# Reordering the projected tiles, the head squares and roots, and the state-output sums of the front stage

**Trace summary.** How to read it: one execution, slowest core, us unless ns; L and a number is a source line. 1 busy time by engine, 2 the same in 40 slices (tenths; PEclk the granted TensorE clock), 3 DMA queues, 4 the chain that set the end, 5 groups by cost and what they waited for, 6 DMA issues and landing times.

```text
span 1709.4 us, 15368 instructions
## 1 busy us (share of the span) xinstructions
PE 1457.1 (85%) x4529; PEld 645.5 (38%) x4529; DVE 1033.6 (60%) x2628; ACT 679.2 (40%) x1984; POOL 681.5 (40%) x751
## 2 busy tenths in 40 slices
PE   7877698999898989889888979797989797888887
PEld 3644474322343333333333334343333333333322
DVE  7445514447758485767666675747484757576654
ACT  3544531224344343434344343434343434343433
POOL 1384000235454443444444445353444444443531
PEclk9988889999898999899999999999999999999999
DMA  8318145599999999999999999999999999999996
GB/s 297 104 44 172 63 167 206 213 380 388 421 422 421 421 422 422 421 422 421 422 421 422 422 422 420 421 422 414 419 413 422 409 424 416 422 416 421 404 422 272
DMA packets 94772, 618.40 MB, mean 362 GB/s; under 512 B 11424, under 2 KB 17648, under 8 KB 24064
## 3 DMA queue, kind: packets, MB, share of 16 engines
q0 software_dynamic: 79184, 573.37, 81.3%
q1 hardware_dynamic: 15504, 44.05, 7.9%
HBM read 612.55 MB, written 5.69 MB: 362 GB/s over the span
## 4 chain that ended last, share of the span: by engine, by line
PE 36%; DMA 30%; DVE 16%; ACT 3%; issue 1%; SPq 0%; POOL 0%; ACTq 0%; POOLq 0%
PE sb_peer_acc L1681 27%; DMA sb_peer_UV<-peer_uv,sb_peer_expert 16%; DMA sb_kept_V<-peer_uv,sb_peer_expert 12%; PE sb_peer_pq L1601 4%; DVE sb_peer_UV L1483 4%; DVE sb_kept_V L1483 2%; PE sb_peer_acc L1620 2%; DMA sb_rows_wq<-wq 2%; ACT sb_peer_dg L1558 2%; DVE sb_peer_hot L1436 1%; DVE sb_peer_f L1439 1%; DVE sb_peer_idx L1379 1%; DVE sb_peer_idx L1387 1%; DVE sb_peer_left L1380 1%; PE sb_peer_psc L1620 1%
## 5 line engine op out<-in xcount | busy, mean ns | idle before, releaser
L1681 PE MATMUL sb_peer_acc<-sb_peer_UV,sb_peer_dg 128*128 128x512 f32 (+1 forms) x1312 | 648.1, 631 | 117.1 <-ACT sb_peer_dg L1558 116.1
L1342 POOL DMA_INDIRECT sb_peer_UV<-peer_uv,sb_peer_expert x328 | 362.6, 1106 | 606.3 <-PE sb_peer_acc L1681 442.3
L1483 DVE CUSTOM_DVE_ANT_0 sb_peer_UV<-sb_peer_UV,sb_rows_xn 128x1024 f32<-128x1024 f32 x328 | 397.6, 1225 | 273.4 <-DMA sb_peer_UV<-peer_uv,sb_peer_expert 272.7
L1681 PE MATMUL sb_peer_acc<-sb_kept_V,sb_peer_dg 128*128 128x512 f32 (+1 forms) x864 | 422.9, 626 | 71.4 <-ACT sb_peer_dg L1558 70.9
L1681 PEld LDWEIGHTS sb_peer_acc<-sb_peer_UV,sb_peer_dg 128*128 128x128 f32 (+1 forms) x1312 | 242.0, 194 | 490.8 <-issue 245.8
L1548 ACT ACTIVATE sb_peer_ga<-sb_peer_a 128x1 f32<-128x1 f32 x544 | 109.8, 202 | 697.6 <-DVE sb_peer_a L1483 687.0
L1342 POOL DMA_INDIRECT sb_kept_V<-peer_uv,sb_peer_expert x216 | 245.0, 1134 | 314.1 <-PE sb_peer_acc L1681 275.3
L1483 DVE CUSTOM_DVE_ANT_0 sb_kept_V<-sb_kept_V,sb_rows_xn 128x1024 f32<-128x1024 f32 x216 | 262.1, 1225 | 178.1 <-DMA sb_kept_V<-peer_uv,sb_peer_expert 177.9
L1681 PEld LDWEIGHTS sb_peer_acc<-sb_kept_V,sb_peer_dg 128*128 128x128 f32 (+1 forms) x864 | 159.8, 194 | 313.1 <-issue 162.5
L1558 ACT ACTIVATE sb_peer_dg<-sb_kept_ident,sb_peer_wt 128x128 f32<-128x128 f32 (+1 forms) x544 | 215.9, 397 | 72.8 <-PE sb_peer_acc L1681 24.7
L1552 ACT ACTIVATE sb_peer_wt<-sb_peer_ga,sb_peer_gate 128x1 f32<-128x1 f32 x544 | 160.2, 294 | 18.7
(11 more groups left out here) (257 smaller groups left out, 1011.0 us busy)
## 6 DMA issues: line engine op xcount, KB each, us to landing
sb_peer_UV<-peer_uv,sb_peer_expert POOLq DMA_INDIRECT x328, 19.5
sb_kept_V<-w_out SPq DMA_DIRECT2D x1, 4096.0 KB, 13.2
sb_kept_V<-peer_uv,sb_peer_expert POOLq DMA_INDIRECT x216, 19.5
sb_rows_wq<-w_in SPq DMA_DIRECT2D x1, 3072.0 KB, 19.3
sb_rows_wq<-xT SPq DMA_DIRECT2D x8, 272.0 KB, 7.1
sb_rows_wq<-w_in SPq DMA_DIRECT2D x8, 256.0 KB, 7.4
sb_rows_wq<-w_mem SPq DMA_DIRECT2D x1, 2048.0 KB, 8.1
sb_rows_wq<-kpad SPq DMA_DIRECT2D x8, 256.0 KB, 9.8
```

What stands on the lines that cost most here:

```text
L1342: pool.indirect_dma_start(slot(n).rearrange("p e c -> p (e c)"), None, d["peer_uv"], bass.IndirectOffsetOnAxis(ap=expert[:, at, s % QS:s % ...
L1483: dve.tensor_tensor_reduce(u, u, K.xn[:, order[k], :], 1.0, 0.0, ALU.mult, ALU.add, a[:, n % RW:n % RW + 1]).then_inc(s_dot, 1)
L1681: mm = pe.matmul(acc[k % 2][:r, c, :], dg[:, n % RD, 0:r], slot(n)[:, 1, c * 512:(c + 1) * 512], start=(s == 0), stop=(s == count[k] - 1))
```

**Old kernel.**

| | before |
|---|---|
| median of 3 runs | 1710.07 us |
| the profiled execution, its own time | 1711.23 us |
| its span in the trace | 1709.4 us |
| TensorE busy | 1457.1 us (85%) |
| VectorE busy | 1033.6 us (60%) |
| ScalarE busy | 679.2 us (40%) |
| GpSimd busy | 681.5 us (40%) |
| DMA, mean over the span | 362 GB/s |
| front stage: last instruction starts | 237.11 us |

**Task.**

```python
xn = rms_norm(x, norm1_g)
u, q, k, v, qm = jnp.split(xn @ w_in, SPLITS, axis=-1)
o_ssm, s_re, s_im = s5_mixer(u, ...)            # complex state scan, then GELU and a gate
q = rope(rms_norm(q, swa_q_norm), pos); k = rope(rms_norm(k, swa_k_norm), pos)
o_swa = swa_prompt(q, k, v, sinks)              # window 128, with sinks; samples use a cache
mk, mv = memory_kv(mem, mem_norm_g, w_mem_kv, mem_k_norm)   # 256 memory tokens, prompt only
o_mem = memory_attention(rms_norm(qm, mem_q_norm), mk, mv)
x = x + concatenate([o_ssm, o_swa, o_mem]) @ w_out
x = x + peer_ffn(rms_norm(x, norm2_g), ...)     # top-k experts, rows gathered from a table
```

**Change tried.** The tiles are projected in the order 0, 1, 2, 5, 6, 3, 4 instead of 0, 1, 5, 6, 2, 3, 4, and the attention units are put in an order that follows it. On VectorE the squares of the heads become a function of their own, which stands before the maxima of an earlier unit. On ScalarE the root (`head_std`) stands before the exps of its round. On TensorE the four `y_sums` stand between attention units from the last projection on, and `y_out` on ScalarE with them. The semaphore of the cached keys and values is split in two, one for the window caches and one for the memory caches (this part of the diff is left out below). No operation is added or taken away.

```diff
 def front(nc, d, K):
-    JOBS = [0, 1, 5, 6, 2, 3, 4]
+    JOBS = [0, 1, 2, 5, 6, 3, 4]
     NJOB = NT + 2
     at = {j: q for q, j in enumerate(JOBS)}
     rows = ROWS + [P, P]
     QU, QZ = UW // 4, ZW // 4
-    units = [("win", 0), ("win", 1), ("mem", 0), ("mem", 1), ("win", 2), ("mem", 2), ("win", 3), ("mem", 3), ("swin", 4), ("smem", 4)]
+    units = [("win", 0), ("win", 1), ("win", 2), ("mem", 0), ("mem", 1), ("mem", 2), ("win", 3), ("swin", 4), ("smem", 4), ("mem", 3)]
+    last = (0, 1, 2, 4, 4, 4, 5, 6, 6, 5)
     NU = len(units)
-    turns = [("T", 0), ("T", 1), ("A", 0), ("T", 2), ("A", 1), ("T", 3), ("T", 4), ("A", 2), ("T", 5), ("A", 3), ("T", 6)]
-    turns += [("A", n) for n in range(4, NU)]
+    turns = [("T", 0), ("T", 1)] + [t for n in range(5) for t in (("A", n), ("T", n + 2))]
+    turns += [("A", n) for n in range(5, NU)]
     turned = {what: n for n, what in enumerate(turns)}
     with Stage(nc, "front") as S:
...
                     act.activation(V[:, :, gs[0]:gs[0] + k, :].rearrange("p r g j -> p g r j"),
                                    pp[:, vbank[n], 0:k * 2 * NC].rearrange("p (g r j) -> p g r j", r=2, j=NC),
                                    ACT.Copy).then_inc(s_ve, 1)
+                head_std(0)
                 for n in range(8):
                     act.wait_ge(s_kt, n + 1)
                     act.activation(ke.rearrange("p (a m e) x -> p a e m x", m=4, e=2)[:, n // 2, n % 2, :, :],
                                    pp[0:C, kbank[n], :].rearrange("p (g j) -> p g j", j=P), ACT.Copy).then_inc(s_ke, 1)
-                head_std(0)
                 heads_out(1)
                 heads_turned_out(0)
...
                 heads_out(2)
                 heads_turned_out(1)
+                head_std(2)
                 exps(0)
-                head_std(2)
                 heads_out(3)
                 probs_turned_out(0)
+                head_std(3)
                 values_out(0)
                 heads_turned_out(2)
                 exps(1)
-                head_std(3)
                 heads_out(4)
                 probs_turned_out(1)
+                head_std(4)
+                values_out(1)
                 heads_turned_out(3)
-                values_out(1)
                 exps(2)
-                head_std(4)
                 heads_out(5)
+                probs_turned_out(2)
                 heads_turned_out(4)
-                probs_turned_out(2)
+                head_std(5)
                 values_out(2)
                 exps(3)
-                head_std(5)
                 heads_out(6)
+                y_out(0)
+                probs_turned_out(3)
+                head_std(6)
+                values_out(3)
                 heads_turned_out(5)
-                probs_turned_out(3)
-                values_out(3)
                 exps(4)
-                head_std(6)
-
+                y_out(1)
+                probs_turned_out(4)
+                exps(5)
+                values_out(4)
                 heads_turned_out(6)
-                exps(5)
-                probs_turned_out(4)
-                values_out(4)
+                exps(6)
+                y_out(2)
                 probs_turned_out(5)
-                exps(6)
                 values_out(5)
+                probs_turned_out(6)
                 exps(7)
-                y_out(0)
-                probs_turned_out(6)
                 values_out(6)
                 exps(8)
-                y_out(1)
+                y_out(3)
                 probs_turned_out(7)
                 values_out(7)
                 exps(9)
-                y_out(2)
                 probs_turned_out(8)
                 values_out(8)
-                y_out(3)
                 probs_turned_out(9)
                 values_out(9)
...
                     dve.wait_ge(s_std, j + 1)
                     dve.reciprocal(rstd[:rows[j], j:j + 1], rstd[:rows[j], j:j + 1]).then_inc(s_rstd, 1)
+                def squares(q):
+                    j = JOBS[q]
+                    r = rows[j]
+                    nh = ROWK if j < NT else 4
+                    zj = z[:r, q % 2, 0:nh * HD].rearrange("p (h c) -> p h c", c=HD)
+                    dve.wait_ge(s_zo, q + 1)
+                    step(dve.tensor_tensor(sq[:r, :nh, :], zj, zj, ALU.mult))
+                    dve.tensor_reduce(hs[:r, :nh], sq[:r, :nh, :], AX.X, ALU.add).then_inc(s_hs, 1)
+
                 def heads(q):
                     j = JOBS[q]
                     r = rows[j]
...
                     g0 = 0 if j < NT else ROWK
                     zj = z[:r, q % 2, 0:nh * HD].rearrange("p (h c) -> p h c", c=HD)
                     out = zn[:r, q % 2, 0:nh * HD].rearrange("p (h c) -> p h c", c=HD)
-                    dve.wait_ge(s_zo, q + 1)
-                    step(dve.tensor_tensor(sq[:r, :nh, :], zj, zj, ALU.mult))
-                    dve.tensor_reduce(hs[:r, :nh], sq[:r, :nh, :], AX.X, ALU.add).then_inc(s_hs, 1)
                     if q >= 2:
                         dve.wait_ge(s_tp, turned["T", q - 2] + 1)
-                    if q >= 4 and JOBS[q - 2] >= NT:
+                    if q >= 2 and JOBS[q - 2] >= NT:
                         dve.wait_ge(s_pm[JOBS[q - 2] - NT], 16)
                     dve.wait_ge(s_hq, q + 1)
                     step(dve.reciprocal(hr[:r, :nh], hr[:r, :nh]))
...
                 state_outputs(1).then_inc(s_Q, 1)
                 dve.wait_ge(s_gr, 32)
                 dve.wait_ge(s_wt, 8)
+                squares(0)
                 heads(0)
                 dve.wait_ge(s_mask, 48)
                 dve.wait_ge(s_ke, 8)
                 k0 = ke[:, :, 0:C]
                 tt(k0, k0, dI, ALU.add).then_inc(s_z, 1)
                 sample_state()
+                squares(1)
                 heads(1)
+                squares(2)
                 maxima(0)
                 heads(2)
                 normalise(0)
+                squares(3)
                 maxima(1)
                 heads(3)
                 normalise(1)
+                squares(4)
                 maxima(2)
                 heads(4)
                 normalise(2)
+                squares(5)
                 maxima(3)
                 heads(5)
                 normalise(3)
+                squares(6)
                 maxima(4)
                 heads(6)
+                normalise(4)
                 maxima(5)
-                normalise(4)
+                maxima(6)
+                normalise(5)
                 dve.wait_ge(s_small, 32)
                 dve.wait_ge(s_te, turned["T", 6] + 1)
                 for m, c0 in enumerate((0, 3)):
                     ins = dve.tensor_tensor(qm[:, 2 * m:2 * m + 2, :, :], widen(qkT[:, c0:c0 + 2, SEQ:T], 2, NSEQ),
                                             widen(bmask, 1, 2), ALU.mult)
                 ins.then_inc(s_qm, 1)
-                normalise(5)
-                maxima(6)
+                normalise(6)
                 maxima(7)
-                normalise(6)
+                maxima(8)
                 normalise(7)
-                maxima(8)
+                normalise(8)
                 maxima(9)
-                normalise(8)
                 normalise(9)
             @block.tensor
...
                 def scores(n):
                     kind, i = units[n]
-                    pe.wait_ge(s_te, turned["T", (1, 1, 3, 3, 4, 4, 5, 5, 6, 6)[n]] + 1 if n else turned["T", 0] + 1)
+                    pe.wait_ge(s_te, turned["T", last[n]] + 1)
                     if n:
                         pe.wait_ge(s_sm, n)
                     else:
                         pe.wait_ge(s_ke, 8)
                     if kind in ("swin", "smem"):
-                        pe.wait_ge(s_cache, 64)
+                        pe.wait_ge(s_cache[kind], 32)
                         pe.wait_ge(s_qm, 1)
                     tok = slice(i * P, i * P + ROWS[i])
                     if kind in ("win", "mem"):
...
                 heads(4)
                 turn(1)
-                turn_heads(3)
                 scores(2)
                 values(1)
+                turn_heads(3)
                 heads(5)
+                turn(2)
                 turn_heads(4)
-                turn(2)
                 scores(3)
                 values(2)
                 heads(6)
-                turn_heads(5)
+                y_sums(0)
                 turn(3)
                 scores(4)
                 values(3)
-
+                turn_heads(5)
+                y_sums(1)
+                turn(4)
+                scores(5)
+                values(4)
                 turn_heads(6)
-                scores(5)
-                turn(4)
                 scores(6)
-                values(4)
+                y_sums(2)
                 turn(5)
+                values(5)
+                turn(6)
                 scores(7)
-                values(5)
-                y_sums(0)
-                turn(6)
+                values(6)
                 scores(8)
-                values(6)
-                y_sums(1)
```

(11 more changed lines are left out.)

**Outcome.** Change in run time: -0.61%.

The changed kernel takes 1700.27 us (median of 4 runs, 1698.35 to 1700.86) against 1710.15 us before (4 runs): a ratio of 0.9939, 95% interval 0.9922 to 0.9957, 9.9 us less. The profiled execution has a span of 1699.0 us against 1709.4 us.

A forecast was written before the change was run, and what follows sets the result against it. The front stage was taken as bound by TensorE's program order, the whole kernel waiting for its end: 23.9 us of holes, less about 5 us for the scan, plus 1 to 2 us elsewhere, 20 us off: 1690 us, range 1681 to 1702 us.

The forecast's parts named there:

- A microsecond of the front is one of the kernel: Front stage: the next stage's loads are issued only after its last instruction, so a microsecond saved there is saved overall.
- TensorE's three long waits, 23.9 us: Front, TensorE: idle 7.98 us before the first memory projection, 6.54 and 9.34 us before the last two tiles' transposes; all attacked.
- Less about 5 us for the scan: TensorE after the last projection: the first state-output sums wait for the scan, taking about 5 us off the gain.
- Plus 1 to 2 us elsewhere: Added to the gain, at places in the kernel not named: 1 to 2 us.
- The strongest way to the other side, late Toeplitz loads: Loads released by the second memory projection come later, stalling first sums and units; 25 us stall gives 1715 us; slower 0.03.

**Why the prediction was right in its time, and where its steps failed.**

The prediction gave 1690 us, 1681 to 1702 us, and the kernel took 1700.27 us: the direction and the range held, the size was half of the 20 us forecast. That the time lies in the range is in part luck, as two of the three parts that were credited earned nothing.

**The main cause of the measured gain is the early roots.** With only the squares and roots moved, in the old order of tiles, units and sums, the kernel took 1696.33 us against 1709.80 us before (0.9920, 0.9903 to 0.9936). With the whole change except the early squares and roots it took 1710.68 us against 1709.42 us (1.0011, 1.0001 to 1.0021). On VectorE the normalisation of one attention unit stands behind the heads of a later tile, so a late root holds both, and TensorE, in order, waits for either. The root takes 0.30 us; what made it late were the exps and the table load ahead of it on ScalarE (the root of tile 0 stood behind evacuations; its share was not tried by itself). In the kernel before, VectorE waited 3.26, 3.14, 2.94, 2.33 and 2.36 us for the roots from the first memory tile to the sample tile; with only the roots moved it waited 0.36 and 0.52 us for two of them and not at all for the others.

**A microsecond of the front is one of the kernel: right.** The front ended 10.84 us sooner and the kernel took 9.9 us less. Over all the runs the change of the front's end (one profiled execution) and that of the time (a median) differ by at most 3.5 us.

**TensorE's three long waits, 23.9 us, were credited whole to the three parts of the change (the tile order, the early roots, the moved sums): this failed.** The waits are 7.98 us before the first memory projection and 6.54 and 9.34 us before the transposes of the last two tiles. They were indeed filled, but the parts are not worth their holes. The late roots were not all of the two later ones: with only the roots moved, the three fell by 2.05, 3.10 and 3.54 us. The new order alone filled the first and had the last projection done 5.4 us sooner, yet the kernel took 1714.92 us (1.0028, 1.0017 to 1.0040), as TensorE waited 8.08 and 10.99 us for VectorE in the stretch where its waits had been 6.54 and 9.34 us. With the roots early the order shows neither gain nor loss: the front ended at 225.50 us with it and at 225.62 us without it, the sums in the tail in both. Nor did the new place of the sums earn anything: with the sums back in the tail the front ended 1.0 us sooner than in the changed kernel and the kernel took 1694.08 us (0.9908, 0.9892 to 0.9925).

**"Less about 5 us for the scan": mis-sized.** The wait was 11.73 us. The prediction had the last projection end some 5 us ahead of a scan that is over at 153.5 us; it ended at 145.7 us, and the scan at 157.3 us. These 6.7 us are most of the some 9 us by which the front's gain of 10.84 us falls short of the forecast. With the scan cut to 48 of 64 steps the front ended 9.35 us sooner, at 217.14 us, and the kernel took 1691.63 us; the prediction had the front end at 214 to 217 us.

**"Plus 1 to 2 us elsewhere": the wrong sign.** The 23.9 us of waits less 11.7 us for the scan would be 12.2 us, and the front gained 10.84 us, so the rest cost some 1.3 us. One loss is at the end: ScalarE waited 3.28 us for VectorE's last maxima and then ran the exps of the last unit, while TensorE waited 4.61 us for an evacuation that stood behind them. With evacuation and exps swapped this wait fell to 0.47 us, the front ended 5.53 us sooner, 4.1 us of it by the swap, and the kernel took 1692.87 us. With the sums back in the tail, where a part of them stands ahead of this wait, it is 1.75 us. The prediction names no wait of this kind.

**The strongest way to the other side, late Toeplitz loads, is a real mechanism, kept short by the early roots.** The state-output sums read what these loads bring. In the changed kernel all but the first of them were issued from 129.35 us, as before the change (129.55 us), and the last landed at 149.6 us. That is 3.9 us after the last projection, which ended 7.7 us behind them before the change and now ends ahead of them, and hidden by the scan, over at 157.3 us; with the shorter scan the last landed at 148.2 us and the first sums began at 148.31 us. With the roots late they were issued from 140.46 us, and the first sums waited 10.32 us for them. The loads hang on the store of the second memory tile's normalised keys, hence on its root.

**What to carry to other kernels.**

Where in-order engines pass tiles to each other, look for a short operation that stands behind a long one on its engine and holds the next engine: here a 0.30 us root behind 3.4 us of exps and table load (139.45 to 142.84 us in the kernel before) was worth more than the reordering of all the projections and sums around it. Before work is moved into a hole of an in-order engine, find the last input of that work; if it lands later than the hole begins, all that stands behind waits too. Undo each part by itself and do it by itself: here the roots carried the gain, and the new order of tiles and units alone cost 5.5 us.

**What the runs showed of the hardware.**

TensorE's speed after a wait. The windows of the changed kernel (busy us, instructions, granted clock, DMA share, GB/s) show that behind the wait of 11.73 us the first sums ran at a granted clock of 0.50, 1.2 GHz, and those from 161.40 us on, behind sums without a wait between them, at 1.00, 2.4 GHz; the values of the samples' memory attention, behind a wait of 4.61 us for an evacuation, ran at 0.50 throughout.

```profile
core 0: us, PE busy (x), PEclk, DMA share, GB/s
157.40:160.50 3.10, 3.04 (x16) 0.50 1.01 428
161.40:163.70 2.30, 2.30 (x26) 1.00 0.05 21
...
214.00:221.00 7.00, 6.92 (x128) 0.50 0.01 2
```

These 128 small matmuls took 4.76 us in the kernel before, behind a wait of 1.06 us, at a granted clock of 0.79 in the mean, and 7.00 us here. The wait just ahead is not what slowed them: the scores ahead of it ran at 0.50 already (206.60 to 209.20 us) and took 2.08 us where the same form took 1.13 us elsewhere, and with the wait cut to 0.47 us, by evacuating ahead of the last exps, the values still took 6.99 us. What lowered the clock there stays open.

GpSimd beside VectorE. The windows of all engines in the changed kernel (busy us and instructions of PE, PEld, DVE, ACT and POOL, then granted clock, DMA share and GB/s) count the scan's instructions in stretches of 4 us:

```profile
core 0: us, PE busy (x) PEld busy (x) DVE busy (x) ACT busy (x) POOL busy (x), PEclk, DMA share, GB/s
73.30:77.30 4.00, 4.00 (x76) 4.00 (x75) 3.69 (x7) 1.62 (x4) 3.49 (x7) 1.00 0.00 0
77.30:81.30 4.00, 4.00 (x60) 3.31 (x56) 0.06 (x1) 2.64 (x6) 3.14 (x11) 1.00 0.02 4
...
94.00:98.00 4.00, 4.00 (x14) 2.32 (x13) 3.71 (x7) 3.21 (x9) 3.45 (x8) 1.00 0.00 0
98.00:102.00 4.00, 4.00 (x13) 2.28 (x12) 0.00 (x0) 0.00 (x0) 3.14 (x12) 1.00 0.00 0
```

With VectorE busy for 3.69 and 3.71 us of the stretch, 7 and 8 of GpSimd's instructions are counted; with VectorE busy for 0.06 and 0.00 us, 11 and 12. In the kernel before, VectorE was idle from 73.3 to 77.3 us, and GpSimd ran 11 there. That VectorE's work slows the scan fits these counts, and VectorE was busy for 51.6 us between 60 and 157 us in the changed kernel and for 44.9 us before, while the scan ended 3.7 us later; it was not tried by itself. The Trainium skill, in "GPSIMD Engine Reference", section "Specifications", names an SBUF interface shared with VectorE and contention with VectorE instructions that have two SBUF inputs; the counts above agree, and the heads' multiplications are such instructions.

A change of table on ScalarE. In the changed kernel's exps and roots the load takes 1.28 us and the next operation starts 0.02 us behind it (138.78 us evacuation of 0.38 us, 139.18 us load, 140.48 us root). The Trainium skill, in "ScalarE: Activation LUTs", section "What ACT_TABLE_LOAD costs", puts a switch at 2.66 us with a drain of 1.38 us; no such drain is seen here, and the measured 1.30 us decides.
